# The last four megabytes of expert weights in eight transfers, and one combine behind the last products

### Which function is being tuned?

```python
def expert_mlp(x, w1, b1, w2, b2):
    u = x @ w1 + b1
    x_glu = jnp.minimum(u[..., ::2], SWIGLU_LIMIT)
    x_lin = jnp.clip(u[..., 1::2], -SWIGLU_LIMIT, SWIGLU_LIMIT)
    return (x_glu * jax.nn.sigmoid(SWIGLU_ALPHA * x_glu) * (x_lin + 1.0)) @ w2 + b2
...
    y = jax.ops.segment_sum(yb.astype(jnp.float32) * row_g[:, None], row_tok, num_segments=T + 1)[:T]
...
    return h + moe(rmsnorm(h, norm2, NORM_EPS), w_router, b_router, w1, b1, w2, b2)
```

### What was edited?

Each of the last four 1 MB transfers becomes two of 512 KB, with a semaphore of its own, so that `down_end` waits after every eight matmuls instead of every 16. The sample tile's combine of the left columns moves from ahead of the last 16 products to behind them.

```diff
-        w2_last = [sem(f"w2_last{j}") for j in range(4)]
+        w2_last = [sem(f"w2_last{j}") for j in range(8)]
...
-        w2_end = w2[0, EXPERTS - 1].rearrange("(p i k) (c m) -> c i p k m", i=2, p=P, m=512)
+        w2_end = w2[0, EXPERTS - 1].rearrange("(p i j k) (c m) -> c i j p k m", i=2, j=2, p=P, m=512)
...
             def load_end(m, c):
                 for i in range(2):
-                    sp.dma_start(ring[:, m + i, :].rearrange("p (k c) -> p k c", k=4), w2_end[c, i]
-                                 ).then_inc(w2_last[2 * c + i], 16)
+                    for j in range(2):
+                        sp.dma_start(ring[:, m + i, 1024 * j:1024 * j + 1024].rearrange("p (k c) -> p k c", k=2),
+                                     w2_end[c, i, j]).then_inc(w2_last[4 * c + 2 * i + j], 16)
...
-                pe.wait_ge(w2_last[j], 16 if main else 16 * loads + 16)
                 for f in range(4 * part, 4 * part + 4):
+                    if f % 2 == 0:
+                        pe.wait_ge(w2_last[4 * c + f // 2], 16 if main else 16 * loads + 16)
                     for a in range(2):
...
-            def combine_end(p, c):
-                for t, (t0, r) in enumerate(TILES):
+            def combine_end(p, c, tiles):
+                for t in tiles:
+                    t0, r = TILES[t]
...
-                combine_end(p, 0)
+                combine_end(p, 0, (0, 1))
                 down_end(1, 1, b)
+
+                combine_end(p, 0, (2,))
                 pe.wait_ge(y_copied, 2 * p + 2)
-                combine_end(p, 1)
+                combine_end(p, 1, (0, 1, 2))
```

### Where does the old version spend its time?

How to read it: one execution, slowest core, us unless ns; L and a number is a source line. 1 busy time by engine, 2 the same in 40 slices (tenths; PEclk the granted TensorE clock), 3 DMA queues, 4 the chain that set the end, 5 groups by cost and what they waited for, 6 DMA issues and landing times.

```text
span 1200.7 us, 13552 instructions
## 1 busy us (share of the span) xinstructions
PE 1158.6 (96%) x5921; PEld 555.2 (46%) x5921; DVE 325.2 (27%) x669; ACT 169.5 (14%) x309; POOL 28.3 (2%) x53
## 2 busy tenths in 40 slices
PE   9999999999999999999999999999999999899998
PEld 8676677645344443434344343434343434343433
DVE  3406333624222321212222221222221212121222
ACT  2124321013111010111011010101010101010111
POOL 4102000000000000000000000000000000000000
PEclk9999998999999999999999999999999999999999
DMA  9733155965999999999999999999999999999996
GB/s 303 239 111 118 35 141 175 381 280 224 379 418 430 435 425 435 433 427 428 434 431 431 432 428 433 429 433 430 431 428 433 432 432 429 431 430 426 428 427 234
DMA packets 44990, 439.99 MB, mean 366 GB/s; under 512 B 3582, under 2 KB 21344, under 8 KB 29552
## 3 DMA queue, kind: packets, MB, share of 16 engines
q1 hardware_dynamic: 42800, 434.19, 87.0%
q0 software_dynamic: 1888, 4.10, 1.2%
q10 hardware_dynamic: 240, 0.79, 0.2%
HBM read 436.38 MB, written 3.67 MB: 366 GB/s over the span
## 4 chain that ended last, share of the span: by engine, by line
PE 64%; DMA 33%; issue 1%; ACT 1%; DVE 1%; ACTq 0%; DVEq 0%
DMA ring<-in_w 33%; PE ps L1108 20%; PE ps L1164 12%; PE ps L685 9%; PE ps L1181 4%; PE ps L889 3%; PE ps L909 2%; PE ps L986 2%; PE ps L675 1%; PE ps L652 1%; PE ps L1123 1%; ACT xnT L1514 1%; PE ps L913 1%; PE ps L994 1%; PE ps L1141 0%
## 5 line engine op out<-in xcount | busy, mean ns | idle before, releaser
L1108 PE MATMUL ps<-ring,hnT 128*64 128x512 f32 x2032 | 444.9, 594 | 9.8 <-DMA ring<-in_w 9.2
L1108 PEld LDWEIGHTS ps<-ring,hnT 128*64 128x64 f32 x2032 | 142.1, 137 | 297.0 <-issue 278.2
L1164 PE MATMUL ps<-ring,xnT 128*64 128x512 f32 x992 | 224.1, 604 | 19.4 <-DMA ring<-in_w 19.4
L1164 PEld LDWEIGHTS ps<-ring,xnT 128*64 128x64 f32 x992 | 76.0, 139 | 163.2 <-issue 160.3
L1977 DVE TENSOR_TENSOR xnT<-ps,b1T 128x512 f32<-128x512 f32 x32 | 22.1, 692 | 448.2 <-PE ps L1123 448.2
L685 PE MATMUL ps<-xnT,ring 128*128 128x320 f32 x400 | 112.6, 436 | 1.1 <-DVE xnT L1607 1.1
L1501 ACT COPY hnT<-ps 128x1024 f32<-128x1024 f32 x32 | 32.4, 1012 | 511.2 <-PE ps L1108 511.2
L1998 DVE TENSOR_TENSOR acc<-acc,ps 128x1024 f32<-128x1024 f32 x32 | 38.9, 1218 | 206.9 <-PE ps L1181 206.9
L685 PEld LDWEIGHTS ps<-xnT,ring 128*128 128x128 f32 x400 | 74.5, 190 | 33.1 <-issue 2.0
L1181 PE MATMUL ps<-xnT,cst 128*128 128x512 f32 (+3 forms) x192 | 79.3, 617 | 1.6
L986 PE MATMUL ps<-cst,region 128*128 128x128 f32 x512 | 61.9, 278 | 0.7 <-issue 0.7
(11 more groups left out here) (286 smaller groups left out, 676.7 us busy)
## 6 DMA issues: line engine op xcount, KB each, us to landing
ring<-in_w SPq DMA_DIRECT2D x71, 4096.0 KB, 39.4
ring<-in_w SPq DMA_DIRECT2D x46, 2048.0 KB, 17.2
ring<-in_w_in SPq DMA_DIRECT2D x17, 1024.0 KB, 7.6
ring<-in_w SPq DMA_DIRECT2D x6, 1024.0 KB, 22.4
ring<-in_w_o SPq DMA_DIRECT2D x2, 2048.0 KB, 13.9
ring<-in_w_a SPq DMA_DIRECT2D x2, 1024.0 KB, 10.3
ring<-in_w_b SPq DMA_DIRECT2D x1, 2048.0 KB, 16.1
acc<-in_x_prompt SPq DMA_DIRECT2D x3, 512.0 KB, 13.1
```

The costliest lines, as they stand in the source:

```text
L1108: mm = pe.matmul(ps[o:o + 64, q // 2, into].rearrange("p (j x) -> p j x", x=4), stationary, columns[:, q], start=(at == 0), stop=(at == KD ...
L1164: mm = pe.matmul(ps[64 * c:64 * c + 64, 6, :], hT[:, which, order_of(f), :], ring[:, slot, D * (f % 2) + 512 * c:D * (f % 2) + 512 * c + 512],
```

### What were the times without the change?

| what | value |
|---|---|
| time, median of three runs | 1204.46 us (1204.33 to 1205.04) |
| the profiled execution's own time | 1202.87 us |
| its span | 1200.7 us |
| TensorE busy | 1158.6 us (96%) |
| granted TensorE clock, mean | 0.993 |
| HBM read | 436.38 MB |
| DMA on the chain that ended last | 33% of the span |

### What happened to the run time?

About level: a run takes 0.27% less time than it did.

| | median | lowest to highest | executions |
|---|---|---|---|
| before | 1204.33 us | 1200.90 to 1205.35 us | 11 |
| after | 1201.26 us | 1197.40 to 1203.13 us | 11 |

The ratio is 0.9973, with a 95% interval of 0.9961 to 0.9986: the kernel became faster by 3.07 us in the median, twice what was forecast and outside the stated range. Both kernels spread over more than 4 us. The profiled execution of after took 1203.13 us with a span of 1201.0 us, 0.3 us longer than the span before: it shows a shorter tail behind a later start.

The account below looks back on a forecast made before the run. The prediction took the kernel to be bound by streaming weights, with only the tail movable. Savings of 0.7 + 0.9 us less some 0.2 us gave 1.4 to 1.5 us, so 1203.0 us, range 1201.9 to 1204.3 us.

Parts of the forecast that it names:

- nearly all of the span would stay as it is: Whole kernel: almost all of the span lies ahead of the change; only what follows the last weight transfers can move.
- The gap ahead of the third megabyte: TensorE, between 32 and 16 left-column products: the 0.70 us wait for the third transfer goes, at best 0.3 us more.
- The sample tile's two matmuls: Left columns' combine: two of six matmuls move into TensorE's 0.85 us wait for ScalarE's copies, saving about 0.9 us.
- 0.2 us taken off for four more waits and a filled gap: TensorE's stream: some 0.2 us lost to four more waits and to the sample tile filling its gap exactly.
- The forecast sum: Kernel's tail: 0.7 + 0.9 us saved less some 0.2 us, giving 1.4 to 1.5 us, or 0.12%.
- Twice as many transfers would land later: Last weight transfers: last landing 4.5 us later would end its products 1.3 us later, kernel 1205.8 us; chance of slower 0.05.

### Why was the prediction wrong in its time and right in its tail?

**The main cause.** The change is worth about 1.6 us, all of it behind the last experts' first products. Measured from ScalarE's last copy ahead of SwiGLU to the end of the span, three traces of kernels without the change take 27.46, 27.36 and 26.87 us (mean 27.23 us), three with it 25.81, 25.45 and 25.60 us (mean 25.62 us). With added matmuls that hold the clock up at two early places, the medians were 1203.86 us without and 1202.36 us with the change, 1.50 us apart. The other 1.5 us of the measured 3.07 us lie ahead of the change, in times that vary from one execution to the next: a kernel with the same work and four unused semaphores came out 2.49 us above the kernel before in the median of the same job, and the change measured a second time gave 0.9992 (0.9977 to 1.0008), about 1 us. The first set of the kernel before was also a slow draw: none of its eleven executions took less than 1200.90 us, while 14 of 35 and 4 of 23 in the later sets took less than 1200 us; with the change four of eleven were at 1197.40 to 1198.18 us. That the 1.5 us was such a draw is inferred from those times; no trace exists of the fastest executions.

**Step that failed: nearly all of the span would stay as it is, so that a range of 2.4 us around a forecast from three times would hold.** The three times before, 1204.33 to 1205.04 us, looked tight, and the profiled execution's 1202.87 us beside them was passed over. In 35 executions of one job the kernel before took 1199.05 to 1205.99 us. The traces show two places that make part of this. Between 197 and 208 us, where TensorE ran matmuls of 16 columns just before, the granted clock fell to 0.50 (1.2 GHz of 2.4) in all six traces without added matmuls, for a loss of 3.4 us in five and 1.7 us in one; 16 matmuls of 320 columns that take 4.55 us at full clock took 6.59 us in it. Near 12 us, after 1.08 us of waiting for VectorE, it fell in two of the six, and 16 matmuls took 6.24 us in place of 4.54 us. ScalarE's copy in the first expert followed the loss: it began at 303.47 us where 1.7 us were lost, at 304.54 to 304.83 us where 3.4 us were, and at 306.43 and 306.60 us where both places had fallen. Later falls, one near 818 us among them, changed these distances by no more than 0.5 us up to the tail. Matmuls added at both places kept the clock at 1.00 there, and ScalarE's last copy ahead of SwiGLU then began within 0.07 us in the two kernels; eight of twelve times of the kernel without the change came within 1.2 us, but the other four ran up to 1210.15 us, and what made those is open.

**The gap ahead of the third megabyte, forecast to give 0.70 us and at best 0.3 us more: right, at its upper end.** With only the transfers halved, the 48 products ran as one group and the tail took 26.24 us, 0.99 us less than the mean without the change. Half-size pieces closed the gap in three of the four traces that have them: weight loads still waited 0.22 to 0.38 us for a transfer there, without holding up a product. In the fourth, the whole change with added matmuls, 0.37 us of the gap stayed.

**The sample tile's two matmuls, forecast to give 0.9 us: right.** With only their order changed, the tail took 26.40 us, 0.83 us less than that mean. The 0.70 us gap stayed, as it should.

**0.2 us taken off for four more waits and a filled gap: at most half of it seen.** The right columns' weights still waited only for ScalarE (0.87 us on the weight path), and eight matmuls ran as one group of 4.00 us. The two parts together gave 1.61 us, against 0.99 + 0.83 = 1.82 us alone; tails without the change differ by 0.6 us, so no loss can be read from that. A narrower stretch scatters less. From the eight products that stand beside that copy, the first of the second matrix of the expert before the last, to the start of VectorE's last addition, the three traces without the change take 23.25, 23.25 and 23.28 us (mean 23.26 us). The halved transfers alone took 1.04 us off it and the order alone 0.87 us, 1.91 us together. The whole change took off 1.79 and 1.87 us where the gap was closed, 0.04 to 0.12 us less than that, and 1.38 us where 0.37 us of it stayed. The forecast sum of 1.4 to 1.5 us stands against 1.6 us.

**Twice as many transfers would land later, the rival for a slower kernel: did not happen.** The last landing stood 15.7 us behind ScalarE's copy before and about 15.4 us after, and the last 16 products waited for no transfer.

### What carries over to other kernels?

A change at the tail of a long kernel is best priced from a mark near it in the trace, in several executions, because the start's draw can be larger than the gain: here 7 us of spread against 1.6 us. Before trusting a small ratio, run the same work twice under two names; if the two differ by as much as the change, compare tails, in kernels whose start is held steady if that can be had. When the last transfers feed the last products, smaller pieces let products start on what has landed (here 0.70 us of waiting became nothing in three traces and 0.37 us in a fourth), and work that needs nothing new belongs into the wait for the copies behind them.

### What did the runs show of the hardware?

By the profile TensorE was busy throughout 198 to 200 us (2.00 of 2.00 us), and its clock fell nonetheless, to 0.50 in the kernel with unused semaphores, with 16-column matmuls before it; one matmul of 192 columns for every two of those products kept it at 1.00. Holding it there won nothing by itself: with the change, ScalarE's last copy ahead of SwiGLU began at 1173.80 us with the added matmuls and at 1173.15 us without them in an execution whose clock fell there.

What the fall near 200 us took differed between executions, 3.4 us of full speed in five traces and 1.7 us in one. The Trainium skill (TensorE: Matmul & The Clock Gate, section "What's actually happening") states two levels of 1.2 and 2.4 GHz, and that the same kernel shows different numbers of slow matmuls from run to run. The traces agree: 0.50 and 1.00, and a loss of 3.4 or 1.7 us at the same place. A fall need not cost the kernel anything: in the repeated run of the change one near 818 us put ScalarE's copy 1.63 us behind that of the kernel before, and by 939.86 us it was level again.
